# Cached keys loaded in runs of 32 floats and turned by VectorE instead of TensorE

### Which function is being tuned?

```python
def forgetting_attend(q, k, v, cq, ck, qpos, kpos):
    s = jnp.einsum('bqhd,bkhd->bhqk', q, k).astype(jnp.float32) * SCALE
    bias = jnp.transpose(cq, (0, 2, 1))[..., :, None] - jnp.transpose(ck, (0, 2, 1))[..., None, :]
    mask = kpos[None, :] <= qpos[:, None]
    s = jnp.where(mask, s + bias, -jnp.inf)
    p = jax.nn.softmax(s, axis=-1)
    return jnp.einsum('bhqk,bkhd->bqhd', p.astype(v.dtype), v)

# in the sample group: k_all = concat(cache_k (8, 256, 16, 64), k (8, 16, 16, 64)), and so v_all
```

### Which lines change?

The keys arrive as blocks of 32 keys by 32 columns: partition group q holds columns 32q to 32q+31 of all keys, 32 keys on its 32 partitions. The runs in HBM are 32 floats long instead of 128, in four loads issued by ScalarE, after VectorE has turned the keys before. VectorE turns each half with one transpose in 32x32 blocks, straight to `kts`, which now has room for all eight streams. TensorE's transposes and the copies of both engines are gone.

```diff
-    ck_v = cache_k.rearrange("o b (t p) h d -> p (o b t) (h d)", p=P)
+    ck_v = cache_k.rearrange("o b (c j) h d -> j (o b c) (h d)", j=BLK)
-    kc = place("kc", [P, BD * BATCH_KEYS, P], F32, R)
+    kc = place("kc", [P, KEY_BLOCKS, BLK], F32, R)
-    kts = place("kts", [P, 4, PAST], F32)
+    kts = place("kts", [P, BD, PAST], F32)
...
-            def cache_keys(a, half):
-
-                if half == 0:
-                    pe.wait_ge(kc_landed, a * 16 + 16)
-                for x in range(2):
-                    pe.wait_ge(tp_free[x], a * 5 + 1 + half)
-                    for n in range(4):
-                        tile = (4 * half + 2 * x) * BATCH_KEYS + n
-                        last = pe.transpose(ps[:, TP[x], n * P:(n + 1) * P], kc[:, tile, :], ident[:, :])
-                    last.then_inc(tp_full[x], 1)
...
-                pe.wait_ge(tp_free[0], a * 5 + 2 + half)
-                pe.wait_ge(tp_free[1], a * 5 + 2 + half)
+                pe.wait_ge(kts_ready, a * 2 + 1 + half)
...
-                                     kts[:, b, :], start=True, stop=True, tile_position=(0, 32 * b))
+                                     kts[:, 4 * half + b, :], start=True, stop=True, tile_position=(0, 32 * b))
...
+            def load_keys(a):
+                for q in range(4):
+                    act.dma_start(kc[BLK * q:BLK * (q + 1), :, :],
+                                  ck_v[:, :, bass.ds(a * P + BLK * q, BLK)]).then_inc(kc_landed, 16)
...
                 if attend:
                     turned_sample(a)
+                    act.wait_ge(kts_ready, a * 2 + 2)
+                    load_keys(hp)
...
             def keys_in(a, half):
-                dve.wait_ge(tp_full[0], a * 5 + 2 + half)
-                nc.vector.tensor_copy(kts[:, 0:2, :].rearrange("p b s -> p (b s)"),
-                                      ps[:, TP[0], :]).then_inc(tp_free[0], 1)
+
+                if half == 0:
+                    dve.wait_ge(kc_landed, a * 64 + 64)
+                nc.vector.transpose(kts[:, 4 * half:4 * half + 4, :].rearrange("p b s -> p (b s)"),
+                                    kc[:, 32 * half:32 * half + 32, :].rearrange("p n d -> p (n d)")
+                                    ).then_inc(kts_ready, 1)
...
-            def load_keys(a):
-                pool.dma_start(kc[:, :, :], ck_v[:, :, bass.ds(a * P, P)]).then_inc(kc_landed, 16)
```

More of the change, by code:

```diff
@@ L61 @@
 BATCH_KEYS = PAST // P
+BLK = 32
+KEY_BLOCKS = BD * PAST // BLK
 SCOL = PAST + P
@@ L361, in streaming_encoder @@
         kc_landed, vc_landed = sem("kc_landed"), sem("vc_landed")
+        kts_ready = sem("kts_ready")
         bias_landed = sem("bias_landed")
@@ L766, in rows_back @@
                     if later(a):
-                        pe.wait_ge(tp_free[x], a * 5)
+                        pe.wait_ge(tp_free[x], a * 3)
                     for t in range(TT):
@@ L820, in turn_prompt @@
                 for x in range(2):
-                    pe.wait_ge(tp_free[x], a * 5 + 3)
+                    pe.wait_ge(tp_free[x], a * 3 + 1)
                     for n in range(3):
@@ L829, in turn_sample @@
                     pe.wait_ge(exp_ready, a * 6 + 5 + x)
-                    pe.wait_ge(tp_free[x], a * 5 + 4)
+                    pe.wait_ge(tp_free[x], a * 3 + 2)
                     for n in range(3):
@@ L836, in mix_prompt @@
             def mix_prompt(a):
-                pe.wait_ge(tp_free[0], a * 5 + 4)
-                pe.wait_ge(tp_free[1], a * 5 + 4)
+                pe.wait_ge(tp_free[0], a * 3 + 2)
+                pe.wait_ge(tp_free[1], a * 3 + 2)
                 pe.wait_ge(max_ready, a * 6 + 2)
@@ L851, in mix_sample @@
             def mix_sample(a):
-                pe.wait_ge(tp_free[0], a * 5 + 5)
-                pe.wait_ge(tp_free[1], a * 5 + 5)
+                pe.wait_ge(tp_free[0], a * 3 + 3)
+                pe.wait_ge(tp_free[1], a * 3 + 3)
                 pe.wait_ge(vc_landed, a * 16 + 16)
@@ L901, in head_pair @@
                 proj(n + 1, more, hp, 1, 0)
-                if attend:
-                    cache_keys(a, 0)
                 proj(n + 2, more, hp, 0, 1)
@@ L906, in head_pair @@
                     scores_sample(a, pa, 0)
-                    cache_keys(a, 1)
                 proj(n + 3, more, hp, 1, 1)
@@ L961, in _ @@
             gate_a(U_GATE, 0, 1)
-            cache_keys(7, 0)
             gate_a(U_GATE, 0, 2)
             scores_sample(7, 1, 0)
-            cache_keys(7, 1)
             gate_a(U_GATE, 0, 3)
@@ L972, in _ @@
             turn_out(7)
-            pe.wait_ge(tp_free[0], 8 * 5)
-            pe.wait_ge(tp_free[1], 8 * 5)
+            pe.wait_ge(tp_free[0], 8 * 3)
+            pe.wait_ge(tp_free[1], 8 * 3)
             gate_b(U_GATE, 0, 0)
@@ L1265, in values_back @@
             def values_back(a):
-                act.wait_ge(tp_full[1], a * 5 + 1)
+                act.wait_ge(tp_full[1], a * 3 + 1)
                 if later(a):
@@ L1285, in exp_sample @@
                                      accum_out=esum[:, e:e + 1]).then_inc(exp_ready, 1)
[L1287 to L1291, removed]
             def turned_prompt(a):
-                act.wait_ge(tp_full[1], a * 5 + 4)
+                act.wait_ge(tp_full[1], a * 3 + 2)
                 nc.scalar.copy(pt_p[:, 1, :], ps[:, TP[1], 0:P + SEQ]).then_inc(tp_free[1], 1)
             def turned_sample(a):
-                act.wait_ge(tp_full[1], a * 5 + 5)
+                act.wait_ge(tp_full[1], a * 3 + 3)
                 nc.scalar.copy(pt_s[:, 1, :], ps[:, TP[1], 0:SCOL]).then_inc(tp_free[1], 1)
@@ L1345, in head_pair @@
                 queries(hp, par)
-                if attend:
-                    keys_in(a, 0)
+                if not attend:
+                    load_keys(hp)
                 slot(n + 2, more)
@@ L1350, in head_pair @@
                     exp_sample(a, 0)
-                    keys_in(a, 1)
                 slot(n + 3, more)
@@ L1381, in sigmoid_a @@
                     act.wait_ge(m_lo_ready, jp)
+                else:
+                    act.wait_ge(kts_ready, 16)
                 nc.scalar.activation(sg_a[:, :, :], ps[:, 0:2, 0:T], ACT.Sigmoid).then_inc(ga_ready, 1)
@@ L1408, in _ @@
             slot(U_GATE + 1, 0)
-            keys_in(7, 0)
             slot(U_GATE + 2, 0)
             exp_sample(7, 0)
-            keys_in(7, 1)
             slot(U_GATE + 3, 0)
@@ L1909, in keys_back @@
             def keys_back(a):
-                dve.wait_ge(tp_full[0], a * 5 + 1)
+                dve.wait_ge(tp_full[0], a * 3 + 1)
                 if later(a):
@@ L1963, in turned_prompt @@
             def turned_prompt(a):
-                dve.wait_ge(tp_full[0], a * 5 + 4)
+                dve.wait_ge(tp_full[0], a * 3 + 2)
                 nc.vector.tensor_copy(pt_p[:, 0, :], ps[:, TP[0], 0:P + SEQ]).then_inc(tp_free[0], 1)
             def turned_sample(a):
-                dve.wait_ge(tp_full[0], a * 5 + 5)
+                dve.wait_ge(tp_full[0], a * 3 + 3)
                 nc.vector.tensor_copy(pt_s[:, 0, :], ps[:, TP[0], 0:SCOL]).then_inc(tp_free[0], 1)
@@ L2512, in _ @@
                                ncs[H * b:H * (b + 1), :]).then_inc(nc_stored, 16)
-            load_keys(0)
             pool.wait_ge(nc_stored, 144)
@@ L2540, in store_rows @@
                 cols = bass.ds(a * P, P)
-                pool.wait_ge(tp_free[0], a * 5 + 1)
+                pool.wait_ge(tp_free[0], a * 3 + 1)
                 pool.sem_inc(pool_waited, 1)
@@ L2544, in store_rows @@
                 pool.dma_start(ks_v[:, cols], k_nat[:, 2, :]).then_inc(k_stored, 16)
-                pool.wait_ge(tp_free[1], a * 5 + 1)
+                pool.wait_ge(tp_free[1], a * 3 + 1)
                 pool.sem_inc(pool_waited, 1)
@@ L2554, in _ @@
                 store_rows(a)
-                pool.wait_ge(tp_full[0], a * 5 + 3)
-                pool.wait_ge(tp_full[1], a * 5 + 3)
-                load_keys(a + 1)
                 pool.wait_ge(max_ready, a * 6 + 6)
```

### What does the profiler show before the change?

How to read it: one execution, slowest core, us unless ns; L and a number is a source line. 1 busy time by engine, 2 the same in 40 slices (tenths; PEclk the granted TensorE clock), 3 DMA queues, 4 the chain that set the end, 5 groups by cost and what they waited for, 6 DMA issues and landing times.

```text
span 1923.4 us, 27724 instructions
## 1 busy us (share of the span) xinstructions
PE 1894.8 (99%) x10426; PEld 1748.9 (91%) x10426; DVE 1088.3 (57%) x1455; ACT 767.1 (40%) x1048; POOL 254.1 (13%) x306
## 2 busy tenths in 40 slices
PE   8999999999999999999999999999999999999997
PEld 8999999989999998887989889899798898998985
DVE  5664444433333324437684775856847758568546
ACT  4344434342323323325443433434434434344333
POOL 1463233220000102000010000100100001001001
PEclk9999999999999999999999999999999999999998
DMA  7458888945443435534485483763944836739541
GB/s 210 120 139 195 184 196 148 204 126 135 127 128 125 130 124 213 170 130 133 153 213 181 115 236 121 157 205 90 229 160 113 243 121 154 207 89 225 190 142 66
DMA packets 222988, 305.18 MB, mean 159 GB/s; under 512 B 16337, under 2 KB 139441, under 8 KB 221200
## 3 DMA queue, kind: packets, MB, share of 16 engines
q1 hardware_dynamic: 195056, 235.98, 42.1%
q0 software_dynamic: 27808, 67.55, 15.7%
HBM read 278.52 MB, written 10.23 MB: 150 GB/s over the span
## 4 chain that ended last, share of the span: by engine, by line
PE 97%; DVE 2%; ACT 0%; issue 0%; DMA 0%; DVEq 0%; SPq 0%; ACTq 0%
PE ps L616 19%; PE ps L618 19%; PE ps L617 19%; PE ps L1089 7%; PE ps L1090 7%; PE ps L1091 7%; PE ps L642 4%; PE ps L643 4%; PE ps L644 4%; PE ps L796 1%; PE ps L862 0%; PE ps L813 0%; PE ps L784 0%; PE ps L867 0%; PE ps L823 0%; PE ps L832 0%
## 5 line engine op out<-in xcount | busy, mean ns | idle before, releaser
L616 PE MATMUL ps<-ht_hi,w_hi 128*128 128x384 f32 x2000 | 675.2, 338 | 7.1 <-DVE ht_lo L1725 3.4
L618 PE MATMUL ps<-ht_hi,w_lo 128*128 128x384 f32 x2000 | 669.3, 335 | 0.0
L617 PE MATMUL ps<-ht_lo,w_hi 128*128 128x384 f32 x2000 | 669.0, 334 | 0.0
L1680 DVE TENSOR_TENSOR w_lo<-w_raw,w_hi 128x1024 fp32r<-128x1024 f32 x181 | 232.4, 1288 | 341.7 <-ACT w_hi L1174 341.5
L616 PEld LDWEIGHTS ps<-ht_hi,w_hi 128*128 128x128 f32 x2000 | 376.1, 188 | 9.7 <-issue 5.6
L617 PEld LDWEIGHTS ps<-ht_lo,w_hi 128*128 128x128 f32 x2000 | 376.2, 188 | 0.5
L618 PEld LDWEIGHTS ps<-ht_hi,w_lo 128*128 128x128 f32 x2000 | 375.8, 188 | 0.0
L1174 ACT CAST w_hi<-w_raw 128x1024 fp32r<-128x1024 f32 x181 | 189.5, 1051 | 281.3 <-PE ps L618 224.2
L2229 DVE TENSOR_TENSOR w_lo<-w_raw,w_hi 128x1024 fp32r<-128x1024 f32 x170 | 206.8, 1221 | 129.9 <-ACT w_hi L1589 129.3
L1589 ACT CAST w_hi<-w_raw 128x1024 fp32r<-128x1024 f32 x170 | 178.4, 1052 | 235.7 <-PE ps L618 121.4
L2229 DVE TENSOR_TENSOR w_lo<-x_raw,w_hi 128x1024 fp32r<-128x1024 f32 x159 | 193.7, 1222 | 103.0 <-ACT w_hi L1589 98.3
(11 more groups left out here) (321 smaller groups left out, 1969.9 us busy)
## 6 DMA issues: line engine op xcount, KB each, us to landing
w_raw<-in_w_ff_dram SPq DMA_DIRECT2D x136, 512.0 KB, 6.5
w_raw<-in_w_in_dram SPq DMA_DIRECT2D x130, 512.0 KB, 7.8
x_raw<-in_w_ff_dram SPq DMA_DIRECT2D x120, 512.0 KB, 6.7
w_raw<-in_w_out_dram SPq DMA_DIRECT2D x32, 512.0 KB, 4.1
kc<-in_cache_k_dram POOLq DMA_DIRECT2D x8, 1024.0 KB, 11.1
vc<-in_cache_v_dram POOLq DMA_DIRECT2D x8, 1024.0 KB, 11.8
w_raw<-in_w_attn_up_dram SPq DMA_DIRECT2D x16, 512.0 KB, 3.5
w_raw<-in_w_ff_dram POOLq DMA_DIRECT2D x14, 512.0 KB, 6.7
```

Source lines behind the costliest of these rows:

```text
L616: pe.matmul(out, wh[:, k, cols], x_hi[:, kk, :], start=(kk == 0), stop=False)
L617: pe.matmul(out, wh[:, k, cols], x_lo[:, kk, :], start=False, stop=False)
L618: last = pe.matmul(out, wl[:, k, cols], x_hi[:, kk, :], start=False, stop=(kk == k_last))
L1680: nc.vector.tensor_tensor(w_lo[:, u % RING, :], w_raw[:, u % RAWS, :], f32(w_hi[:, u % RING, :]), ALU.subtract).then_inc(lo_ready, 1)
```

### How fast was the old version?

| what | value |
|---|---|
| median of 3 executions | 1927.94 us (1927.61 to 1929.02) |
| the profiled execution's time | 1924.92 us |
| its span in the profile | 1923.4 us |
| TensorE matmul busy | 1894.8 us (99%) |
| VectorE busy | 1088.3 us (57%) |
| ScalarE busy | 767.1 us (40%) |
| GpSimd busy | 254.1 us (13%) |
| hardware DMA queue | 195056 packets, 235.98 MB, 42.1% of 16 engines |
| software DMA queue | 27808 packets, 67.55 MB, 15.7% of 16 engines |
| TensorE's share of the chain that ended last | 97% |

### What did the forecast say?

TensorE was taken to set the pace of the head-pair stage. From 1928 us, 17 us of transposes and pauses were taken off and 3 us added with the waits for keys: 1914 us, range 1908 to 1968.

### Did it help?

Change in run time: +3.8%.

The changed kernel takes 2001.52 us (1998.46 to 2002.62, 4 executions) against 1927.78 us for the kernel before: a ratio of 1.0383, 95% interval 1.0372 to 1.0395. It is 74 us slower.

The account below looks back on a forecast made before the run.

Parts of the forecast that it names:

- The saving on TensorE: Head-pair stage: two blocks of transposes at 0.85 us and one pause of 0.4 leave TensorE, 2.1 us a pair, 17 in eight.
- VectorE, charged with nothing: Head-pair stage: two transposes of 1024 columns replace two copies of 512; some 20 us idle in a pair, so no cost.
- ScalarE, credited with two copies less: Head-pair stage: ScalarE loses two copies; no time was given for this, and none for issuing the loads.
- The landing of the keys: Key loads, 8192 packets of 128 bytes for 2048 of 512: land in 15 to 22 us, at most 1 us waits a pair.
- The stage's room for DMA work: Head-pair stage: DMA share of 0.62 at 183 GB/s beside 0.96 at 153 was read as not saturation.
- The rival that I named: Small packets cost nearly as much as large; keys land after some 30 us, TensorE waits 8 us in seven pairs: 1967 us; slower 0.40.

### Why was the prediction wrong?

**The main cause.** ScalarE, which also casts the weights and makes TensorE's inputs, is held while it issues the four loads of a pair: 109.6 us in eight sets. TensorE waited 69.5 us for what stands behind them (55.6 us for attention rows, 13.9 us for weights), and by estimate lost most of the rest at the lower clock after these waits. With the loads given to GpSimd the kernel took 1933.13 us: 68 of the 74 us went, and with them every wait of ScalarE on an issue. The big loss needs both the short runs and ScalarE's queue:

| | issued by GpSimd | issued by ScalarE |
|---|---|---|
| runs of 128 floats, TensorE turns | 1926 to 1928 us (before) | 1939.35 us |
| runs of 32 floats, VectorE turns | 1933.13 us | 2001.52 us (the change) |

Nor was it the landing of the keys: in the changed kernel TensorE never waited for them. When the four loads were kept on ScalarE's queue but spread over its order, the hold fell to 13.8 us and the kernel still took 1986.57 us, because TensorE then waited 57.7 us for keys that hadn't landed. There the last load was issued only 6 to 10 us before VectorE could turn the keys, so that run doesn't tell a slow queue from a place too late in the order.

**The saving on TensorE, forecast at 17 us.** The mechanism was right, the size a little too high. I had counted two blocks of transposes at 0.85 us and one pause, 2.1 us a pair. With the keys of the first pair loaded and the other seven loads left out, the way from the first score matmuls to the last took 242.3 us instead of 255.3: 1.86 us a pair, about 15 us in eight.

**VectorE, charged with nothing.** Right. Its transpose of 1024 columns took 1.24 us, and with the seven loads left out TensorE waited for none of them. The Trainium skill (page "Vector Engine (DVE) Microarchitecture Reference", section "3.8 The reshape front-end and per-opcode configuration") has this transpose sustain one element per cycle and lane; the trace shows 1.21 ns a column (1238 / 1024), and no row shows the engine's cycle.

**ScalarE, credited with two copies less.** This is the step that failed. I credited ScalarE with the two copies that it loses and charged its four new issues with nothing, without a reason. They held it for 109.6 us in eight sets: in one pair the first load of the set was taken in 0.33 us, the next three kept ScalarE for another 10 us, and the longest wait behind a set was 18.6 us. The Trainium skill (page "DMA: Bandwidth & Descriptors", section "SWDGE vs HWDGE vs iDMA") says that the hardware path of SyncE and ScalarE sets up faster than GpSimd's. For the first load of a set the trace agrees, 0.33 against 1.05 us. For a set of four it doesn't: 10.47 us in one pair on ScalarE, 4.3 us on GpSimd.

**The landing of the keys, forecast at 15 to 22 us with at most 1 us of waits in a pair.** The figure came out: in the changed kernel a set landed 23 us after its first issue in the first pair and 15 to 20 us after it in the other seven (15.4 us in one, where VectorE turned the keys 10.7 us later), and TensorE had no wait for keys. That packets of 128 bytes are cheaper than those of 512 held too: on ScalarE's queue they kept an engine for some 17 and 51 ns. But the figure was luck in part, as it was worked out from a premise that was wrong: that the load before was 2048 packets. By the queue's rows it was 272 packets a pair on GpSimd's queue, 2112 with the same runs on ScalarE's, 8256 with runs of 32 floats there, and 320 with those on GpSimd's. GpSimd's queue puts many runs into a packet; ScalarE's makes a packet of every run. The same page and section of the Trainium skill gives packets of preferably up to 4096 bytes for GpSimd's path. The rows agree: three loads more are 48 packets more, so 16 for each load, and the 256 that are left come to 4096 bytes each for a megabyte. The profile's shares of 16 engines, times the span, give the time that a pair's keys kept all 16 engines: on ScalarE's queue 3.6% of 1999.8 us over 8 pairs, 9.0 us, and with runs of 128 floats there 2.8% of 1937.9, 6.8 us. On GpSimd's queue, less the share that it has without keys (14.1% of 1928.3 us, from the run with seven loads left out), it is by the same working about 8.8 us for runs of 32 floats and 3.8 us for runs of 128; this is an estimate, as the share without keys differs between runs.

**The stage's room for DMA work.** I read the DMA share of 0.62 to 0.96 as not saturated. The share itself is no ceiling, as it was 1.19 in a stretch of the changed kernel. But loads got in each other's way: with runs of 32 floats on GpSimd's queue a load of weights landed after 10.8 us instead of 7.8, and VectorE waited 28.8 us for biases. With the keys loaded behind the biases the weights landed after 8.0 us, and VectorE waited 17.7 us for keys and 12.4 us for biases. That the 5 us more of all 16 engines in a pair of 36.5 us were more than the stage had to give would fit, and is only argued. From first to last scores the first of these kernels took 264.0 us (163.4 to 427.4), 21.7 us more than with seven of the eight sets left out: 3.1 us a pair, against 1.86 us saved. So with runs of 32 floats on GpSimd's queue the kernel was still 6.8 us slower than before (1933.13 against 1926.31 us).

**The rival that I named,** small packets that land late and cost 1967 us, had the right sign and the wrong place: in the changed kernel TensorE never waited for keys. It did so when the loads were spread, with the last of them issued late. The time of 2001.52 us lies above this rival's as well.

**The clock.** I had no term for it. After a wait of 5.27 us TensorE's matmuls started 0.32 us apart instead of 0.17 for about 4 us. The stage lost 74 us net on top of some 15 us saved, so 89 us; 69.5 us of that are waits. By my estimate the lower clock after them accounts for most of the other 20: if each of eight pauses is followed by 4 us at a granted clock of 0.50, as the one that I looked at is, and so by a loss of 2 us, they make 16.

**What stays open.** Why ScalarE is held, and by what limit of its queue: packets, bytes or loads in flight. With runs of 128 floats all four loads of a pair have 2112 packets, about as many as the changed kernel's first load of a set, and yet ScalarE was held for 4 us a pair. Nor was it tried whether the keys come faster on ScalarE's queue without the weights beside them, whether spread loads work when all four are issued well ahead, or what SyncE would make of them.

### What carries over to other kernels?

An engine that issues loads can be held by its own queue: look at the time that its issues take, above all of several back to back, and at what stands behind them in its order. When a load is cut into shorter runs, count its packets on the queue that will carry it, and the time per packet there, before counting what another engine saves. Other loads of a stage can come later for it even where no engine waited for a load before, so look at their landing times too. When a load is spread over an engine's order, count the time from its last part to its use.

### What was not expected of the hardware?

- One megabyte with the same runs of 512 bytes was 272 packets from GpSimd's queue and 2112 from ScalarE's; with runs of 128 bytes 320 and 8256.
- A first load of 2064 packets is taken from ScalarE in 0.33 us, a second right behind it in 5.77 us. GpSimd's issues took 1.05 to 1.10 us each.
- A packet of 128 bytes kept an engine for about 17 ns (3.6% of 16 x 1999.8 us over 66048 packets), one of 512 bytes for 51 ns (2.8% of 16 x 1937.9 us over 16896). A quarter of the bytes took a third of the time. One load of 256 KB landed after 9.3 us in runs of 128 bytes and after 11.3 us in runs of 512 (medians on ScalarE's queue, in the changed kernel and in the one before with the issue moved). With the four short loads spread over ScalarE's order it was 12.1 us.
